# The first block of a twelve-stage kernel, taken by slices of 256 channels

## The diff under test

x is loaded ahead of all large weights, normalised (times `rstd` alone), and turned at once into `turned_x`, channels on the partitions. The first modulation is made for four slices of 256 channels as columns: `first_w` holds the weights of a slice, shift and scale, and serves as the stationary operand with one column of `c` as the moving one. In the first slice all eight tiles go that way; in the others VectorE sums tiles 0 to 3 and TensorE takes the sum and tiles 4 to 7. Bias and gain are turned with the other small rows. VectorE applies scale and shift to each tile of `turned_x` with per-partition scalars; ScalarE takes the high part, VectorE the low. A weight unit of the first block holds 256 channels of gate and up together. Two more units (4 and 5) are split before the block's SiLU.

```diff
+        turned_x = nc.alloc_sbuf_tensor_at("turned_x", [P, 8, S], F32, offset=y_at)
 sync:
-            first_load(0)
-            first_load(1)
             sp.dma_start(x[:, :, :], t["x"].rearrange("b (t p) n -> p (b t) n", p=P)).then_inc(x_landed.sem, 16)
-            load(0)
-            load(1)
-            first_load(2)
-            first_load(3)
+            for q in range(4):
+                load(q)
+                first_load(q)
 scalar:
-            act.dma_start(scale_all[:, :], t["gains"][0, :].partition_broadcast(P)).then_inc(gain_landed.sem, 16)
-            for half, dst in enumerate((gate_all[0:1, :], temp[0:1, 0:1024])):
-                act.dma_start(dst, t["bias_ada"][0:1, 1024 * half:1024 * half + 1024]).then_inc(bias_row_landed.sem, 16)
+            def first_highs(q):
+                for tile in (2 * q, 2 * q + 1):
+                    act.wait_ge(first_made.sem, tile + 1)
+                    activate(h_high[:, tile, :], turned_x[:, tile, :], ACT.Copy).then_inc(first_high.sem, 1)
...
             for tt in range(TT):
                 norm(0, tt)
-            shift_out(0)
             high(0, 0)
+            for half in range(2):
+                act.wait_ge(h_turned.sem, h_turned.at(0, h_count(0, 1, half)))
+                activate(turned_x[:, 4 * half:4 * half + 4, tokens(1)], fours(turn_bank(0, 1, half)), ACT.Copy
+                         ).then_inc(x_turned_act.sem, 1)
...
+            first_highs(0)
+            for q in range(1, 4):
+                high(0, q)
+                first_highs(q)
+            high(0, 4)
+            high(0, 5)
 vector:
+            def first_slice(q):
+                dve.wait_ge(first_done.sem, q + 1)
+                linked(tensor(first_mod[:, q], first_acc(q).rearrange("p (a t) -> p a t", a=2),
+                              first_bias[:, :, 2 * q:2 * q + 2], ALU.add))
+                linked(tensor(first_mod[:, q, 1, :], first_mod[:, q, 1, :],
+                              first_params[:, 16 + 2 * q:18 + 2 * q], ALU.mult))
...
+                for i in range(2):
+                    tile = turned_x[:, 2 * q + i, :]
+                    nc.vector.tensor_scalar(tile, tile, first_mod[:, q, 1, i:i + 1], first_mod[:, q, 0, i:i + 1],
+                                            ALU.mult, ALU.add).then_inc(first_made.sem, 1)
+                for tile in (2 * q, 2 * q + 1):
+                    dve.wait_ge(first_high.sem, tile + 1)
+                    tensor(h_low[:, tile, :], turned_x[:, tile, :], h_high[:, tile, :].bitcast(F32), ALU.subtract
+                           ).then_inc(first_h.sem, 1)
...
+            low(0, 0)
+            first_slice(0)
+            for q in range(1, 4):
+                first_sum(q, range(4))
+                low(0, q)
+                first_slice(q)
+            low(0, 4, with_sums=False)
+            low(0, 5)
 tensor:
+            def first_tile(q, k, c, start):
+                for j in range(4):
+                    last = mm(first_acc(q)[:, j:j + 1], first_w[:, q, k, P * j:P * j + P], c, start=start and j == 0,
+                              stop=False, skip_group_check=True)
+                return last
+
             def first_direct(q, tiles):
                 for k in tiles:
                     pe.wait_ge(first_landed[q][k // 4].sem, 16)
-                    mm(first_acc(q), probs_t[:, P * k:P * k + P], first_w[:, q, k, :], start=False, stop=False,
-                       skip_group_check=True)
+                    last = first_tile(q, k, c_act[:, 0, k:k + 1], k == tiles[0])
+                return last
...
+                def first_group(q, tt, is_up):
+                    wh, wl = weights(s, q, 2)
+                    c = slice(512 * is_up, 512 * is_up + 512)
+                    for i in range(2):
+                        tile = 2 * q + i
+                        pe.wait_ge(first_h.sem, tile + 1)
+                        last = triple(bank[2 * is_up + tt][:, :], h_high[:, tile, tokens(tt)], h_low[:, tile, tokens(tt)],
+                                      wh[:, i, c], wl[:, i, c], tile == 0)
...
                 def first_block():
+                    for q in range(3):
+                        first_group(q, 0, 0)
+                        first_group(q, 0, 1)
+                        first_direct(q + 1, range(4, 8))
+                        first_summed(q + 1, 4 * (q + 1), 0)
+                        first_group(q, 1, 0)
+                        first_group(q, 1, 1)
+                    first_group(3, 0, 0)
+                    first_group(3, 0, 1)
+                    first_group(3, 1, 0)
                     turn_hidden(0, 0)
+                    first_group(3, 1, 1)
...
+            for tt in range(TT):
+                for half in range(2):
+                    turn_h(0, tt, half)
+            pe.wait_ge(c_ready.sem, 1)
+            first_direct(0, range(8)).then_inc(first_done.sem, 1)
```

More of the change, by code:

```diff
@@ L115 @@
 SPLIT = {"f": (0, 1, 2, 3, 4, 5), "a": (1, 2, 3), "b": (0, 1, 2, 3, 4, 5)}
-QKG, POOLS, CONVW, CVEC, PARAMS = 0, 8, 16, 64, 80
+QKG, POOLS, CONVW, CVEC, PARAMS, ROWS = 0, 8, 16, 64, 80, 104
 ID, UPTO, ONES, CAUSAL, CONSTS = 0, 128, 256, 384, 640
@@ L186, in build @@
         eps = sb("eps", [P, 2])
+        first_params = shift_all[:, 0:24]
+        first_mod = shift_all[:, 32:48].rearrange("p (q a t) -> p q a t", q=4, a=2)
         cum_both = nc.alloc_sbuf_tensor_at("cum_both", [P, S], F32R, offset=bias_at + 4 * S)
@@ L218, in h_count @@
         def h_count(s, tt, half, merged=0):
-            return merged + (2 * half + tt if s == 0 else 2 * tt + half) + 1
+            return merged + 2 * tt + half + 1
         def turn_bank(s, tt, half):
-            return acc[:, 512 * tt:512 * tt + 512] if s == 0 and half else bank[tt + 2 * half][:, :]
+            return acc[:, 1536:2048] if s == 0 and (tt, half) == (1, 1) else bank[tt + 2 * half][:, :]
         def acc_at(tt, half):
@@ L339, in build @@
         ada_folded = signal("ada_folded", 6, 0, 6)
-        mod_ready = signal("mod_ready", 6, 6, 6, 2)
-        gain_landed = signal("gain_landed", 16, 16, 16, 16)
+        mod_ready = signal("mod_ready", 6, 6, 6)
+        gain_landed = signal("gain_landed", 16, 16, 16)
         x_ready = signal("x_ready", 4, 4, 4)
@@ L348, in build @@
         h_turned = signal("h_turned", 4, 8, 8)
-        h_high_ready = signal("h_high_ready", 4, 8, 8)
-        h_ready = signal("h_ready", 4, 8, 8)
+        h_high_ready = signal("h_high_ready", 4, 8, 8, -4)
+        h_ready = signal("h_ready", 4, 8, 8, -4)
         chain = signal("chain")
@@ L410, in build @@
         first_landed = [[signal(f"first_landed{q}_{part}") for part in range(2)] for q in range(4)]
-        first_shift = signal("first_shift")
-        bias_row_landed = signal("bias_row_landed")
+        x_turned_dve = signal("x_turned_dve")
+        x_turned_act = signal("x_turned_act")
+        first_mod_ready = signal("first_mod_ready")
+        first_made = signal("first_made")
+        first_high = signal("first_high")
+        first_h = signal("first_h")
         zeros_ready = signal("zeros_ready")
@@ L416, in build @@
         c_ready = signal("c_ready")
-        c_spread = signal("c_spread")
         first_part = signal("first_part")
@@ L438, in unit_source @@
         def unit_source(s, k):
-            if s == 0:
-                k = {1: 2, 2: 1}.get(k, k)
+            if s == 0 and k < 4:
+                return t["ffn_first"][k], 2
             layer, l = s // 3, (s // 3) % 2
@@ L505, in raw_of @@
             return raw[:, m % RAW, :], raw_landed[m % RAW].sem, 16 * (m // RAW + 1)
-        FIRST_AT = (0, D, 512, D + 512)
-        first_bias = [gate_all[0:1, 0:512], temp[0:1, 0:512], gate_all[0:1, 512:1024], temp[0:1, 512:1024]]
         def first_acc(q):
-            return acc[:, 512 * q:512 * q + 512]
+            return acc[:, 512 * q:512 * q + 4]
+        first_bias = first_params[:, 0:16].rearrange("p (a t) -> p a t", a=2)
         @block.sync
@@ L548, in load_gain @@
                 sp.dma_start(scale_all[:, :], t["gains"][s + 1, :].partition_broadcast(P)).then_inc(gain_landed.sem, 16)
-            sp.dma_start(tok_f[0:PARAMS, 2048:2048 + P], t["rows"]).then_inc(rows_landed.sem, 16)
+            sp.dma_start(tok_f[0:ROWS, 2048:2048 + P], t["rows"]).then_inc(rows_landed.sem, 16)
             sp.dma_start(const[:, :], t["const"]).then_inc(const_landed.sem, 16)
@@ L553, in first_load @@
                 for part in range(2):
-                    c0 = FIRST_AT[q]
-                    sp.dma_start(first_w[:, q, 4 * part:4 * part + 4],
-                                 ada_cols[0][:, 4 * part:4 * part + 4, c0:c0 + 512]
+                    sp.dma_start(first_w[:, q, 4 * part:4 * part + 4], t["first_w"][q][:, 4 * part:4 * part + 4]
                                  ).then_inc(first_landed[q][part].sem, 16)
-            first_load(0)
-            first_load(1)
             sp.dma_start(x[:, :, :], t["x"].rearrange("b (t p) n -> p (b t) n", p=P)).then_inc(x_landed.sem, 16)
```

(93 more changed lines are left out.)

## The computation

```python
c_act = jax.nn.silu(c)
mod = (c_act @ w_ada[l] + b_ada[l]).reshape(B, N_MOD, D_MODEL)
h = modulate(rms_norm(x, norm_gain[l, 0]), mod[:, 0], mod[:, 1])   # normalised * gain * (1 + scale) + shift
x = x + 0.5 * mod[:, 2][:, None, :] * swiglu(h, ffn_w_gate[l, 0], ffn_w_up[l, 0], ffn_w_down[l, 0])
```

## Where the time went without the edit

| | |
|---|---|
| median of three runs | 2643.68 us (2643.59 to 2643.74) |
| the profiled execution | 2643.91 us, span 2642.1 us |
| PE busy | 2614.3 us, 99% |
| DVE busy | 2027.2 us, 77% |
| ACT busy | 1338.6 us, 51% |
| chain that ended last | PE 94%, DVE 4%, issue 1%, DMA 1% |
| DMA | 634.17 MB, mean 240 GB/s |

### One profiled run, no edit

The page is one execution under the profiler, slowest core; times in us unless marked ns, Lnnn a source line. Parts: engine busy times, 40 slices in busy tenths (PEclk is TensorE's granted clock), DMA queues, the critical chain, the costliest instruction groups (busy, mean ns, idle before and its releaser), DMA issues.

```text
span 2642.1 us, 33396 instructions
## 1 busy us (share of the span) xinstructions
PE 2614.3 (99%) x13499; PEld 2184.4 (83%) x13499; DVE 2027.2 (77%) x2314; ACT 1338.6 (51%) x1514; POOL 0.8 (0%) x6
## 2 busy tenths in 40 slices
PE   7999999999999999999999999999999999999998
PEld 4888877888888877888888899888888889997887
DVE  6878888878777888877877767777787786867844
ACT  3445566544445566544544534555454454456543
POOL 0000000000000000000000000000000000000000
PEclk9999999999999999999999999999999999999999
DMA  8986855777776864688687758548768767774752
GB/s 303 321 283 224 285 202 176 257 272 251 269 272 223 297 235 154 231 279 283 222 289 265 262 195 278 186 140 294 266 212 284 266 228 258 237 239 131 249 199 85
DMA packets 316450, 634.17 MB, mean 240 GB/s; under 512 B 12419, under 2 KB 76099, under 8 KB 316297
## 3 DMA queue, kind: packets, MB, share of 16 engines
q1 hardware_dynamic: 303760, 620.78, 68.4%
q10 hardware_dynamic: 12536, 11.25, 1.5%
HBM read 630.88 MB, written 8.97 MB: 242 GB/s over the span
## 4 chain that ended last, share of the span: by engine, by line
PE 94%; DVE 4%; issue 1%; DMA 1%; ACT 0%; SPq 0%; DVEq 0%; ACTq 0%
PE bank L1581 21%; PE bank L1583 20%; PE bank L1582 20%; PE acc L1581 9%; PE acc L1583 9%; PE acc L1582 8%; PE bank L1719 1%; PE bank L1642 1%; DVE w_both L1048 1%; PE bank L1890 1%; DVE softmax L1283 1%; DMA x<-in_x 1%; PE acc L1812 0%; PE bank L1665 0%; PE acc L1872 0%
## 5 line engine op out<-in xcount | busy, mean ns | idle before, releaser
L1048 DVE TENSOR_TENSOR w_both<-raw,w_both 128x2048 fp32r<-128x2048 f32 x412 | 942.0, 2289 | 413.9 <-ACT w_both L607 413.4
L607 ACT ACTIVATE w_both<-raw 128x2048 fp32r<-128x2048 f32 x412 | 786.7, 1913 | 479.4 <-PE bank L1583 314.3
L1581 PE MATMUL bank<-w_both,h 128*128 128x512 f32 x1888 | 750.5, 398 | 2.0 <-DVE h L1154 2.0
L1583 PE MATMUL bank<-w_both,h 128*128 128x512 f32 x1888 | 736.7, 390 | 0.0
L1582 PE MATMUL bank<-w_both,h 128*128 128x512 f32 x1888 | 735.9, 390 | 0.0
L1581 PEld LDWEIGHTS bank<-w_both,h 128*128 128x128 f32 x1888 | 355.0, 188 | 76.5 <-issue 3.7
L1583 PEld LDWEIGHTS bank<-w_both,h 128*128 128x128 f32 x1888 | 354.8, 188 | 75.3
L1582 PEld LDWEIGHTS bank<-w_both,h 128*128 128x128 f32 x1888 | 355.4, 188 | 70.5 <-issue 1.0
L1092 DVE SCALAR_TENSOR_TENSOR ada_sum<-raw,c_act,ada_sum 128x512 f32<-128x512 f32 x476 | 357.5, 751 | 16.5 <-DMA raw<-in_w_ada_all 2.4
L1581 PE MATMUL acc<-w_both,y 128*128 128x512 f32 x896 | 353.3, 394 | 0.0
L1583 PE MATMUL acc<-w_both,y 128*128 128x512 f32 x896 | 349.4, 390 | 0.0
(11 more groups left out here) (219 smaller groups left out, 2393.9 us busy)
## 6 DMA issues: line engine op xcount, KB each, us to landing
raw<-in_w_ada_all SPq DMA_DIRECT2D x136, 1024.0 KB, 5.2
raw<-in_w_in SPq DMA_DIRECT2D x128, 1024.0 KB, 5.4
raw<-in_ffn_down_all SPq DMA_DIRECT2D x88, 1024.0 KB, 5.1
raw<-in_ffn_gate_all SPq DMA_DIRECT2D x80, 1024.0 KB, 5.1
raw<-in_ffn_up_all SPq DMA_DIRECT2D x80, 1024.0 KB, 5.9
raw<-in_ffn_side_all SPq DMA_DIRECT2D x16, 1024.0 KB, 5.2
raw<-in_w_branch SPq DMA_DIRECT2D x12, 1024.0 KB, 7.1
first_w<-in_w_ada_all SPq DMA_DIRECT2D x8, 1024.0 KB, 14.4
```

What stands on the lines that cost most here:

```text
L607: activate(halves_of[n][0], src, ACT.Copy).then_inc(high_ready.sem, 1)
L1048: tensor(halves_of[n][1], raw_of("unit", s, k, 0)[0], halves_of[n][0].bitcast(F32), ALU.subtract).then_inc(low_ready.sem, 1)
L1581: mm(dst, a_h, b_h, start=start, stop=False, skip_group_check=True)
L1583: return mm(dst, a_l, b_h, start=False, stop=True, skip_group_check=True)
```

## Measured

Change in run time: +0.51%.

The changed kernel takes 2656.64 us (median; 2654.82 to 2658.63) against 2643.64 us for the kernel before in the same runs: a ratio of 1.0051, 95% interval 1.0034 to 1.0069. It is slower by 13.0 us.

The account below looks back on a forecast made before the run. TensorE bounds only in part; the first block's end sets the change. 15.6 + 7 + 3 + 2 = 27.6, then 22.1, 13.2, 0.4 and 2: 65.3 us, 2 later; about 6 for the clock makes 8: 2651.5 us, range 2639 to 2664.

Parts of the forecast that it names:

- Where the change acts: First feed-forward block: TensorE has almost no idle time after it, so its earlier or later end is the change in time.
- The start: Head of the queue: x lands near 8 us, not 20.27, and is turned by 15.6, removing some 12 us of waiting.
- The steps of VectorE and ScalarE: Ahead of the block's first weight matmuls: 2 us, within the 27.6 us sum.
- The columns at the full clock: Modulation on TensorE: 92 one-column fp32 matmuls, 0.22 us apart; 7 us for the first slice, 4.4 for each later one.
- The clock: First block: 3 us for the first part at the half clock, and about 6 us for one-column stretches lowering the clock.
- 96 weight matmuls: First block on TensorE: matmuls 0.23 us apart, 22.1 us in the sum.
- a thin stretch lowers the clock: Kernel before: granted clock fell to 0.55 at 28 to 34 us; one-column stretches expected to cost some of the same.
- The wait for SiLU: First block on TensorE: about 2 us of waiting for SiLU behind two added splits.
- the forecast end of the block: First block on TensorE: 65.3 us, 2 later than before, with about 6 us expected on top for the clock.
- The way to the other side: One-column matmuls pack at 0.11 us and the clock holds: 10 us off 65.3, giving 2636 us; chance of faster 0.22.

## Review

### Why the prediction was right, and where its sizes were off

The forecast was slower by 8 us, 2651.5 us with a range of 2639 to 2664; measured were 13.0 us more than before, 2656.64 us.

**The main cause.** The modulation of the first block is now made by 184 fp32 matmul instructions of one column, each with its own weight load, on the in-order engine that also does the weight matmuls, and TensorE's clock is at half for much of them and for the weight matmuls behind them. With 64 equal columns streamed per instruction in place of one, more work with the same loads, the kernel took 2643.82 us, not to be told from the kernel before (ratio 1.0005, 0.9996 to 1.0014): 12.8 of the 13.0 us go with the low clock. For the three later slices the trace of that kernel shows it: the granted clock was 1.00 and the span 7.5 us shorter, although the first slice was as slow in that execution as in the changed kernel. For the first slice one trace shows it, of a kernel with 64 columns there alone: the columns took 7.37 us in place of 13.65, and the kernel 2650.49 us. For the other executions of these two kernels it is inferred from their times.

The columns' own time, at the full clock 184 times 0.101 to 0.110 us or some 19 to 20 us by estimate, is what uses up the gain of the earlier x; this is argued from the sums and not shown alone. With the direct columns of slices 1 to 3 left out, and half of their input channels with them, the kernel took 2640.11 us, not clear of the kernel before either (0.9982 to 1.0002).

**Where the change acts: right.** The forecast said that what the first block ends earlier or later is the change in the time. The block ends 14.5 us later (77.75 us; before, 63.24 in the trace and 63.1 in the forecast), and the span is 14.5 us longer.

**The start: right.** The forecast let x land near 8 us in place of 20.27 and the columns begin at 15.6; ScalarE started on x at 8.67 us, and the columns began at 15.18. The steps of VectorE and ScalarE between the first columns and the first weight matmul were put at 2 us and took 1.90.

**The columns at the full clock: right.** 0.11 us per instruction (0.22 per matmul of two) was read off matmuls of eight columns. One column took 0.101 at the full clock (in the kernel without the direct columns), 64 columns 0.110. The Trainium skill, "TensorE: Matmul & The Clock Gate", section "LDWEIGHTS (loading the stationary operand)", gives a weight load as its number of columns over 1.2, in ns, by estimate 107 ns for 128 columns. The spacing of load and matmul together is close to that at the full clock, 101 to 110 ns; at the half clock the runs show 213.

**The clock: the term that was mis-sized.** The prediction allowed 3 us for the start of the first slice and "about 6" for the rest, 9 together. The trace holds this:

| part | forecast, full clock | took | more |
|---|---|---|---|
| first slice, 64 column instructions | 7.0 us | 13.65 us | 6.7 |
| slices 1 to 3, 120 column instructions | 13.2 us | 6.26 + 5.80 + 5.35 = 17.41 us | 4.2 |
| 96 weight matmuls | 22.1 us | 4.36 + 6.90 + 7.36 + 9.17 + 1.47 = 29.26 us | 7.2 |

That is about 18 us, twice what was allowed. The third row was the one least seen: a weight matmul costs 0.43 us in place of 0.23 until the clock is back, and there is a stretch of columns ahead of each of the three later slices. That a thin stretch lowers the clock, as taken from the kernel before, was right in kind; there it came once at full size, here at each slice. In part this was luck: TensorE waited half of the time ahead of that one fall (1.99 us busy from 24 to 28 us), while in slices 1 to 3 the clock fell with TensorE busy throughout, and no row of the kernel before showed that one column per load would do the same. The Trainium skill says on the same page, in the section "Part 1: The HAM clock gate", that "the default state is throttled, and activity releases the throttle". The clock did come back each time under weight matmuls (0.43 us apart up to 44.06 us, 0.23 from 44.38); but an engine that the profile calls busy throughout (7.00 of 7.00 us at a granted clock of 0.72) can still lack it.

**The wait for SiLU: not there.** The forecast put 2 us on the wait behind two added splits. In the changed kernel TensorE never waits for it. With the clock held the wait appears (1.71 us with 64 columns, 2.36 without the direct columns). So TensorE came too late for it.

So 9 us too little for the clock, less 2 for the wait and less about 0.5 for the start and the steps behind the first slice, takes the forecast end of the block from 65.3 + 6 = 71.3 us to the 77.7 us of the trace.

**The way to the other side: neither half held.** It asked for one-column matmuls at 0.11 us and a steady clock. A matmul is two instructions and took 0.20 to 0.22 us even at the full clock, and the clock did not hold. Where it was made to hold, with 64 columns, the kernel only draws level with the one before.

Left open: how far the fall is due to the streaming, and how far to the weight loads, was not taken apart; the runs show only that 64 columns on the same loads prevented it in slices 1 to 3, and that eight instructions of one column in place of forty did not bring it. Why the first slice ran at the full clock in one trace with 64 columns and at the half clock in another stays open too.

### What to carry to other kernels

A matrix-vector product whose matrix is the stationary operand pays a weight load for every 128 by 128 block, and a run of them between wide matmuls can halve TensorE's clock for both. Judge such stretches by the spacing of starts and the granted clock, not by the busy share. If the form has to stay, try a wider moving operand first: here 64 equal columns cost 0.110 us per instruction against 0.101 for one, and gave back 12.8 us.

### What the runs showed of the hardware

- One-column fp32 matmuls, each with its own weight load, TensorE busy without a gap: in the three kernels traced with forty of them in each of slices 1 to 3, all nine stretches ended with the clock at half. The same loads with 64 columns kept it at 1.00 in three stretches out of three. In the first slice 64 columns ran at 0.115 us in one trace and at 0.215 in another.
- A wait of 1.90 us right behind a stretch at the full clock was followed by a fall about a microsecond after it (start to start 0.23 us at 24.52, 0.43 from 25.45 on). A wait of 2.36 us behind weight matmuls at the full clock was followed by one too (granted clock 0.50 from 60 to 62 us), a wait of 1.71 us was not.
- The granted clock reads 1.00 at the start of a trace even where the starts stand at the half-clock spacing: in the changed kernel 1.00 from 32 to 34 us, with weight matmuls 0.43 us apart. There the starts tell the clock, not that column.
